# Keys by token from transposing transfers of whole blocks, in place of transposes on TensorE

### What is the reference?

```python
s = jnp.einsum('bhtd,bhsd->bhts', q, k) * W
num = inter[..., None] * jnp.einsum('bhtd,bhde->bhte', q, C) + jnp.einsum('bhts,bhse->bhte', s, v)
...
w_end = jnp.exp(b[..., -1:] - b + ig - m_new[..., None])
decay = jnp.exp(b[..., -1] + m - m_new)
C_new = decay[..., None, None] * C + jnp.einsum('bhs,bhsd,bhse->bhde', w_end, k, v)
n_new = decay[..., None] * n + jnp.einsum('bhs,bhsd->bhd', w_end, k)
```

### What was edited?

For each head SyncE issues transfers that read a block of `kT` (512 tokens of one half of the features; and the meta and sample tokens by themselves) and write it transposed into SBUF. Blocks go to two buffers in turn (`kblk`); the sample's k has two more, by head (`kS`), the meta tokens' one (`kM`). The transposes on TensorE, ScalarE's copy of the sample's k and the k half of the bank are gone; the last head, whose v was computed earlier, takes no bank at all in this place. ScalarE reads k from SBUF for `kw` and `kwj`. The projection that overwrites a block of `kT` waits for the transfer that read it.

```diff
             if s < 68:
-                if t == 0:
-                    pe_vk(pe, h, SC)
-                    pe_S(pe, h, SC)
-                    pe_vk(pe, h, 0)
-                else:
-                    pe_vk(pe, h, t)
-                    pe_S(pe, h, t)
+                for ct in ([SC] if t == 0 else []) + [t]:
+                    if h < 3:
+                        pe_v(pe, h, ct)
+                    if ct > 0:
+                        pe_S(pe, h, ct)
...
-            for dc in range(2):
-                ins = pe.transpose(out=psb(bank)[0:L, 512 + 128 * dc:640 + 128 * dc], in_=kT[:, dc, c0:c0 + L], identity=ident[:, :])
-            ins.then_inc(*tick("pe_vk", h, ct))
...
+        def sp_k(sp, h, b):
+            if b == 4:
+                if h >= 2:
+                    sp.wait_ge(*due("act_kwj", h - 2, NSEQ - 1))
+                    sp.wait_ge(*due("pe_Un", h - 2))
+                if h >= 1:
+                    sp.wait_ge(*due("act_kw", h - 1, 0))
+                sp.wait_ge(*is_free(("k", 2 * h + 1, 4)))
+                for dc in range(2):
+                    sp.dma_start_transpose(out=kM[:, 128 * dc:128 * dc + 128], in_=kT[:, dc, CM0:CM0 + 128]).then_inc(*land(f"kS{h % 2}", h, 4, dc))
+                for dc in range(2):
+                    sp.dma_start_transpose(out=kS[h % 2][:, 128 * dc:128 * dc + 128], in_=kT[:, dc, CS:CS + 128]).then_inc(*land(f"kS{h % 2}", h, 4))
+                return
+            i = 4 * h + b
+            if i >= 2:
+                sp.wait_ge(*due("act_kw", (i - 2) // 4, 4 * ((i - 2) % 4) + 4))
+            sp.wait_ge(*is_free(("k", 2 * h + 1, b)))
+            for dc in range(2):
+                sp.dma_start_transpose(out=kblk[i % 2][:, :, 128 * dc:128 * dc + 128], in_=kT[:, dc, 512 * b:512 * b + 512]
+                                       ).then_inc(*land(f"kblk{i % 2}", h, b))
...
+        def act_kw(act, h, ct):
+            L = CHUNKS[ct][1]
+            act.wait_ge(*k_ready(h, ct))
+            if 17 * h + ct >= 2:
+                act.wait_ge(*due("pe_U", *divmod(17 * h + ct - 2, 17)))
+            act.activation(out=kw_of(h, ct)[0:L, :], in_=k_of(h, ct)[0:L, :], func=AF.Copy, scale=ex(2, ct, h)[0:L]).then_inc(*tick("act_kw", h, ct))
...
             act.wait_ge(*due(f"pe_{x}", row, b))
+            if x == "k" and row >= 2:
+                act.wait_ge(*k_ready(row // 2 - 1, SC if b == 4 else 4 * b + 1))
...
+            sp_k(sp, 0, 4)
+            sp_k(sp, 0, 0)
             for J in range(4):
                 load_C(J)
             for s in range(NSTEP):
                 h, t = step_of(s)
+                if h < 4 and t in (1, 5, 9):
+                    sp_k(sp, h, (t + 3) // 4)
+                if h < 3 and t == 12:
+                    sp_k(sp, h + 1, 4)
+                if h < 3 and t == 14:
+                    sp_k(sp, h + 1, 0)
```

More of the change, by code:

```diff
@@ L226, in bank_table @@
         if s < 68:
-            if t == 0:
-                rotate([("vk", h, SC)], range(2))
-                seq.append((("S", h, SC), 2))
-                rotate([("vk", h, 0)], range(2))
-            else:
-                rotate([("vk", h, t)], range(2))
-                seq.append((("S", h, t), 2))
+            chunks = ([SC] if t == 0 else []) + [t]
+            for ct in chunks:
+                if h < 3:
+                    rotate([("v", h, ct)], range(2))
+                if ct > 0:
+                    seq.append((("S", h, ct), 2))
         if not fill_last(s):
@@ L331, in build_pass @@
         kT = sb("kT", [128, 2, TT], BF16)
+        kblk = [sb(f"kblk{i}", [128, 4, 256], BF16) for i in range(2)]
+        reg_a = sb("reg_a", [128, 6656])
         cst = sb("cst", [128, C_N])
@@ L380, in get @@
                 return a
-        reg_a = sb("reg_a", [128, 6650])
         reg_b = sb("reg_b", [128, 1024])
@@ L410, in build_pass @@
         g_rt = cv.get([16, 4])
-        cv = Carve(reg_a, 6650)
+        cv = Carve(reg_a, 6656)
         u_ = [cv.get([128, UW]) for _ in range(2)]
@@ L436, in build_pass @@
         hn = [cv.get([128, 256], BF16) for _ in range(3)]
-        ktok = cv.get([128, 256], BF16)
+        cv.off = -(-cv.off // 8) * 8
+        kS = [cv.get([128, 256], BF16) for _ in range(2)]
+        kM = cv.get([128, 256], BF16)
         cv = Carve(reg_b, 1024)
@@ L973, in act_v3, with pe_v @@
             act.activation(out=vall[0:L, ct, 0:256], in_=ps[0:L, bank_of[("v3", ct)], 0:256], func=AF.Copy).then_inc(*freed(("v3", ct)))
-        def pe_vk(pe, h, ct):
+        def pe_v(pe, h, ct):
             c0, L = CHUNKS[ct]
[L978 to L986, removed]
+            w_ready(pe, "v", h)
+            bank = pe_claim(pe, ("v", h, ct))
+            wv = wslot[W_SLOT[("v", h)]]
+            for k in range(8):
+                ins = pe.matmul(out=ps[0:L, bank, 0:256], lhsT=xnT[:, k, c0:c0 + L], rhs=wv[:, k, :], start=(k == 0), stop=(k == 7))
+            ins.then_inc(*tick("pe_v", h, ct))
@@ new lines, in k_of, with k_ready @@
+        def k_of(h, ct):
+            if ct == 0:
+                return kM
+            if ct == SC:
+                return kS[h % 2]
+            return kblk[(4 * h + (ct - 1) // 4) % 2][:, (ct - 1) % 4, :]
+        def k_ready(h, ct):
+            if ct in (0, SC):
+                return due(f"kS{h % 2}", h, 4)
+            b = (ct - 1) // 4
+            return due(f"kblk{(4 * h + b) % 2}", h, b)
+        def sp_k(sp, h, b):
[15 more added lines that the diff above has]
+            sp.wait_ge(*is_free(("k", 2 * h + 1, b)))
@@ L987, in pe_vk, with act_v @@
             for dc in range(2):
-                ins = pe.transpose(out=psb(bank)[0:L, 512 + 128 * dc:640 + 128 * dc], in_=kT[:, dc, c0:c0 + L], identity=ident[:, :])
-            ins.then_inc(*tick("pe_vk", h, ct))
-        def act_vk(act, h, ct):
+                sp.dma_start_transpose(out=kblk[i % 2][:, :, 128 * dc:128 * dc + 128], in_=kT[:, dc, 512 * b:512 * b + 512]
+                                       ).then_inc(*land(f"kblk{i % 2}", h, b))
+        def act_v(act, h, ct):
             L = CHUNKS[ct][1]
[L993 to L1007, removed]
@@ new lines, in act_v @@
+            act.wait_ge(*due("pe_v", h, ct))
+            if ct != SC and 17 * h + ct >= 3:
+                act.wait_ge(*due("pe_U", *divmod(17 * h + ct - 3, 17)))
+            if ct == SC and h == 2:
+                act.wait_ge(*due("pe_T1", 0, NSEQ - 1))
+            act.activation(out=v_of(h, ct)[0:L, 0:256], in_=ps[0:L, bank_of[("v", h, ct)], 0:256], func=AF.Copy).then_inc(*freed(("v", h, ct)))
+        def act_kw(act, h, ct):
[4 more added lines that the diff above has]
+            act.activation(out=kw_of(h, ct)[0:L, :], in_=k_of(h, ct)[0:L, :], func=AF.Copy, scale=ex(2, ct, h)[0:L]).then_inc(*tick("act_kw", h, ct))
@@ L1068, in act_kwj @@
                 act.wait_ge(*due("dve_Wm", h))
-                act.wait_ge(*is_free(("vk", h, SC)))
+                act.wait_ge(*k_ready(h, SC))
             if J >= 2:
                 act.wait_ge(*due("pe_T1", *divmod(J - 2, 16)))
-            act.activation(out=kwj[J % 2], in_=ktok[:, :], func=AF.Copy, scale=Wf[h % 2][:, j:j + 1]).then_inc(*tick("act_kwj", h, j))
+            act.activation(out=kwj[J % 2], in_=k_of(h, SC), func=AF.Copy, scale=Wf[h % 2][:, j:j + 1]).then_inc(*tick("act_kwj", h, j))
         def pe_Un(pe, h):
             pe_claim(pe, ("Un", h))
-            pe.wait_ge(*is_free(("vk", h, SC)))
+            pe.wait_ge(*k_ready(h, SC))
             pe.wait_ge(*due("dve_Wm", h))
             for dc in range(2):
-                ins = pe.matmul(out=ps[:, 7, 16 * dc:16 * dc + 16], lhsT=ktok[:, 128 * dc:128 * dc + 128], rhs=Wm[:, :], start=True, stop=True)
+                ins = pe.matmul(out=ps[:, 7, 16 * dc:16 * dc + 16], lhsT=k_of(h, SC)[:, 128 * dc:128 * dc + 128], rhs=Wm[:, :], start=True, stop=True)
             ins.then_inc(*tick("pe_Un", h))
@@ L1094, in pe_NS @@
             if h < 3:
-                pe.wait_ge(*due("act_va", h, SC))
+                pe.wait_ge(*is_free(("v", h, SC)))
             pe.matmul(out=ps[:, 6, 0:257], lhsT=s_of(SC)[:, :], rhs=v_of(h, SC)[:, 0:257], start=True, stop=False)
@@ L1103, in pe_NR @@
             if h < 3:
-                pe.wait_ge(*due("act_va", h, ct))
+                pe.wait_ge(*is_free(("v", h, ct)))
             pe.matmul(out=ps[:, 3, 0:257], lhsT=s_of(ct)[:, :], rhs=v_of(h, ct)[:, 0:257], start=True, stop=False)
@@ L1112, in pe_U @@
             pe_claim(pe, ("U", h, ct))
-            pe.wait_ge(*is_free(("vk", h, ct)))
+            pe.wait_ge(*due("act_kw", h, ct))
+            if h < 3:
+                pe.wait_ge(*is_free(("v", h, ct)))
             for dc in range(2):
@@ L1470, in scalar_program @@
                 if s < 68:
[L1471 to L1475, removed]
+                    for ct in ([SC] if t == 0 else []) + [t]:
+                        if h < 3:
+                            act_v(act, h, ct)
+                        if ct != SC:
+                            act_kw(act, h, ct)
```

### What does the profiler show before the change?

The page is one execution under the profiler, slowest core; times in us unless marked ns, Lnnn a source line. Parts: engine busy times, 40 slices in busy tenths (PEclk is TensorE's granted clock), DMA queues, the critical chain, the costliest instruction groups (busy, mean ns, idle before and its releaser), DMA issues.

```text
span 732.1 us, 15925 instructions; the slowest of 8 cores (727.3 to 732.1 us)
## 1 busy us (share of the span) xinstructions
PE 685.0 (94%) x4545; PEld 397.7 (54%) x4545; DVE 403.7 (55%) x942; ACT 349.6 (48%) x752; POOL 118.6 (16%) x320
## 2 busy tenths in 40 slices
PE   1899999999999999899998999998998799999995
PEld 1655545545445566666666666666674345455542
DVE  2874727347273366555566654665335546666653
ACT  2753433323233566565666665665654534333421
POOL 2450000000000112111111211311112102111120
PEclk9999999999999999999999999999999999999999
DMA  8999121110232533262192632643525756555422
GB/s 204 311 199 154 30 45 30 14 32 15 60 73 53 113 95 88 67 166 85 51 194 91 144 95 67 139 123 87 134 70 123 181 177 202 187 185 179 167 94 110
DMA packets 50963, 84.83 MB, mean 116 GB/s; under 512 B 4126, under 2 KB 39074, under 8 KB 50866
## 3 DMA queue, kind: packets, MB, share of 16 engines
q1 hardware_dynamic: 45410, 64.41, 27.9%
q0 software_dynamic: 5472, 19.42, 16.4%
HBM read 75.83 MB, written 27.85 MB: 142 GB/s over the span
## 4 chain that ended last, share of the span: by engine, by line
PE 86%; issue 4%; DVE 3%; DMA 3%; ACT 2%; POOL 0%; SPq 0%; DVEq 0%; ACTq 0%; POOLq 0%
PE ps L683 46%; PE ps L1273 16%; PE ps L984 5%; PE ps L965 2%; DMA yT<-xp 2%; PE ps L1115 2%; PE ps L703 2%; PE ps L1107 2%; PE ps L1154 2%; PE ps L1158 2%; PE ps L1222 1%; PE ps L1105 1%; DMA xnT<-xp 1%; PE ps L1016 1%; PE ps L988 1%
## 5 line engine op out<-in xcount | busy, mean ns | idle before, releaser
L683 PE MATMUL ps<-xnT,wslot 128*128 128x512 bf16 (+2 forms) x1920 | 385.6, 350 | 8.1 <-ACT reg_t L831 3.7
L683 PEld LDWEIGHTS ps<-xnT,wslot 128*128 128x128 bf16 x1920 | 170.5, 99 | 165.2 <-issue 10.8
L1273 PE MATMUL ps<-wslot,yT 128*128 128x512 bf16 x556 | 124.2, 382 | 1.0 <-DVE xnT L1303 1.0
L1198 POOL TENSOR_TENSOR stt<-stt,mhalf 128x1 f32<-128x1 f32 x68 | 37.4, 549 | 354.1 <-DVE stt L1191 354.1
L1180 DVE BATCH_NORM_STATS2 stt<-ps 128x6 f32<-128x256 f32 x68 | 29.2, 429 | 107.6 <-PE ps L1107 107.6
L1273 PEld LDWEIGHTS ps<-wslot,yT 128*128 128x128 bf16 x556 | 53.6, 98 | 64.0 <-issue 3.1
L898 DVE SCALAR_TENSOR_TENSOR yT<-ps,cst,yT 128x512 bf16<-128x512 f32 (+1 forms) x40 | 26.5, 670 | 61.7 <-ACT yT L808 59.9
L1006 ACT ACTIVATE reg_a<-ps,EX 128x256 bf16<-128x256 bf16 (+1 forms) x68 | 32.5, 478 | 57.6 <-PE ps L988 57.6
L984 PE MATMUL ps<-wslot,xnT 128*128 128x256 bf16 (+1 forms) x432 | 56.0, 273 | 0.7
L1303 DVE TENSOR_TENSOR xnT<-ps,xnT 128x512 f32<-128x512 f32 x34 | 23.3, 688 | 49.5 <-PE ps L1273 46.6
L984 PEld LDWEIGHTS ps<-wslot,xnT 128*128 128x128 bf16 (+1 forms) x432 | 41.4, 97 | 16.0 <-issue 1.7
(11 more groups left out here) (177 smaller groups left out, 847.7 us busy)
## 6 DMA issues: line engine op xcount, KB each, us to landing
reg_a<-sC SPq DMA_DIRECT2D x64, 256.0 KB, 3.4
C_sample<-reg_a SPq DMA_DIRECT2D x64, 256.0 KB, 2.4
wslot<-wi POOLq DMA_DIRECT2D x28, 512.0 KB, 7.4
yT<-xp SPq DMA_DIRECT2D x16, 512.0 KB, 7.8
xnT<-xp SPq DMA_DIRECT2D x16, 512.0 KB, 4.7
y_prompt<-xnT SPq DMA_DIRECT2D x16, 512.0 KB, 2.9
wslot<-wo POOLq DMA_DIRECT2D x8, 512.0 KB, 7.7
C_prompt<-reg_a SPq DMA_DIRECT2D x4, 256.0 KB, 3.4
```

The lines of the kernel that those rows point to most:

```text
L683: ins = pe.matmul(out=ps[:, bank, 0:n], lhsT=wt[:, k, f0:f0 + 128], rhs=xnT[:, k, c0:c0 + n], start=(k == 0), stop=(k == 7))
L1198: pool.tensor_tensor(out=s[:, 11:12], in0=s[:, 10:11], in1=mhalf[:, :], op=ALU.pow).then_inc(*tick("pool_pow", i))
L1273: ins = pe.matmul(out=ps[:, bank, :], lhsT=yT[:, ic, c0:c0 + 128], rhs=wt[:, o0:o0 + 512], start=(ic == 0), stop=(ic == 15))
```

### What were the times without the change?

| what | before |
|---|---|
| time, median of 3 runs | 732.91 us (732.64 to 733.06) |
| the profiled execution: time / span | 733.62 us / 732.1 us |
| TensorE busy | 685.0 us, 94% of the span |
| VectorE / ScalarE / GpSimd busy | 403.7 / 349.6 / 118.6 us |
| chain that ended last | TensorE 86%, issue 4%, VectorE 3%, DMA 3%, ScalarE 2% |
| TensorE busy in the stretch 285 to 342 us | 53.65 of 57.00 us |
| TensorE busy in the stretch 395 to 450 us | 52.27 of 55.00 us |
| TensorE busy in the stretch 560 to 690 us | 123.38 of 130.00 us |

### What happened to the run time?

New time over old: 0.9947, so faster.

| what | before | after |
|---|---|---|
| time, median (7 runs each) | 733.06 us | 729.23 us |
| ratio, 95% interval | | 0.9947 (0.9929 to 0.9965) |
| mean granted clock of the 8 cores | 0.9929 | 0.9908 |
| mean span of the 8 cores in the same runs | 729.4 us | 725.3 us |

The account below looks back on a forecast made before the run. The prediction took TensorE, busy for 94% of the span, to bound the part that changes. It took 7.9 us for 72 pairs off 732.9, with the transfers hidden, giving 725.0 us, range 722.0 to 732.0.

Parts of the forecast that it names:

- lead of some 20 us: Transposing transfers on SyncE's queue: a block asked for four steps ahead, SyncE up to one behind, leaving some 20 us.
- The feared case: Transposing transfers take over 25 us, hold up C, TensorE runs dry some 16 times; near 750 us; slower given 0.15.
- the price of a pair: TensorE, two k transposes per chunk: 0.11 us a pair, 72 pairs 7.9 us, nearly all on the path.
- That a bank comes free: Before the scaling of k, a bank comes free: worth tenths of a microsecond where TensorE stood.

### Why was the prediction right in its sign and wrong in its size?

The direction and the mechanism of the transfers were right. That a block of k would land well within its lead of some 20 us held: it took 4.0 us in the median, 11.8 at most, and no engine waited for one. The lead was 18 to 40 us, though it had been worked out from a step of 7.4 us that is the long last one of a head; a plain step takes 5.65. The feared case, transfers of over 25 us that leave TensorE dry, didn't come. The time lay inside the forecast range; the gain was 3.8 us where 7.9 were forecast.

The step that failed is the price of a pair, the two transposes of a chunk: "a pair holds the engine for 0.11 us", times 72, "nearly all of it on the path, as TensorE has hardly any idle time there". The main cause of the outcome is that most of that TensorE time wasn't on the path: it filled time in which TensorE would have stood for another engine. With all 144 transposes put back on TensorE, read by nobody, and everything else as after, the kernel took 731.03 us against 729.23. They are worth 1.8 us by the medians, and the two 95% intervals of their ratios to the kernel before overlap (0.9955 to 0.9983 and 0.9929 to 0.9965). That run had fewer stretches at half the clock; in the shortest times of the heads, which hold none, the transposes are worth 3.2 us. Neither is near 7.9. The paces in the traces are sharper than the medians:

- In heads 0 to 2 the pair was worth 0.04 us in most plain steps, 5.65 us a step to 5.61, and 0.10 in a few late ones. The projection unit behind the scores waits for a bank that ScalarE empties. After the change it starts 0.14 us behind ScalarE's end, before it 0.18: the bank had come free just 0.04 us early. With other work moved into the gap, single steps took 5.53 us, which is the full 0.11 less; later steps didn't keep it, for a reason that is open. The three heads gained 3.4 us together (1.0, 0.9 and 1.4), where 54 pairs make 5.9.
- In head 3, from the step on that has output units, the pair was worth nothing: 8.50 us a step with it and without. VectorE adds an output unit and only then scales the scores, whose bank TensorE needs next; that chain, 1.20 us from the start of the add, sets the pace. With the scaling ahead of the add, the new kernel takes 8.12 us a step, the old one 8.56. With this order (and the update of C moved on TensorE) in both, the change brings 7.1 us: 733.22 to 726.08. That isn't the forecast gain come true: by the shortest times 4.8 us of it stand in these later steps of head 3, where the old kernel's units wait for a bank, and only 1.6 in heads 0 to 2.

Two things took more of the gain back. Stretches of 3.4 us at half the clock came more often, 24 on the eight cores in place of 14 in the profiled executions, and the mean clock of the timed runs fell from 0.9929 to 0.9908; ten more stretches of 1.2 us on eight cores are some 1.5 us a core, an estimate. Whether the missing transposes bring these stretches isn't shown: two kernels without transposes of k on TensorE, with other orders of work, had 9 and 10. And the last load of the output weights, just in time before, came late: TensorE waited 1.6 us for it in the mean of the cores in place of 0.2, on one core 5.4. The transfers may have a part in that: with them left out the wait was 0.6 us in the mean, and the kernel took 727.93 us; with them and the transposes put back it was 2.3 us. With the transfers and the other orders, though, it was 0.2 and 0.5 us.

One term was put too low. That a bank comes free was called "worth tenths of a microsecond". The first step of head 3 went from 8.92 to 6.94 us; in it TensorE had waited 0.7 us for a bank that ScalarE had yet to empty of a projection of k, and 0.9 us for one from which it still copied the sample's k. With the transposes back on TensorE in unused columns it was still 7.17, so 1.75 of these 2.0 us belong to the bank and to ScalarE's copies, not to TensorE's work. That is nearly half of the whole gain.

### What carries over to other kernels?

A busy engine is not yet the path. Before counting an instruction's time as saved, look at what the next instruction behind it waits for, and compare its start with the end of the engine that frees its buffer. If it starts hardly later behind that end than waits are seen to take elsewhere (0.18 us here, where the wait takes 0.14), only the difference can be gained; the rest of the removed time turns into a wait that the profile hadn't listed, since its length was zero. A freed buffer can be worth more than the freed work, and the gain may need one reordering on another engine to show.

### What did the runs show of the hardware?

The transposing transfers cost the DMA engines more than their bytes. In the trace after, on the slowest core, their 18,432 packets of 256 bytes took 28.9 ns each in the mean (25.7 with the transposes put back), and the 34,940 packets of 1,024 bytes of the same queue 54.5 ns. By that, an estimate for 16 engines: some 140 to 160 GB/s of busy time for the transposing packets and some 300 for the plain ones. The shares of the queue point the same way: 64.41 MB in 29.5% of the engines' span with the transfers left out, 69.13 MB in 33.7% with them. The Trainium skill, "Advanced Engine Details and Errata", X-Bar Transpose (TRN2), says that such DMAs are as fast as regular ones; this trace doesn't agree, with about half the rate beside plain loads and stores. No run here has plain packets of 256 bytes to compare, so how much of that is their size stays open.

A granted clock of half isn't a property of the program alone: at the same place, after the same 0.88 us of work in some 2.8 us, core 5 fell to it and core 1 didn't.
